# Late modulation blocks among the pool projection's chunks, transposes of the middle norms at other places, a norm of layer 0's end on ScalarE

**Profiler page.** The page is one execution under the profiler, slowest core; times in us unless marked ns, Lnnn a source line. Parts: engine busy times, 40 slices in busy tenths (PEclk is TensorE's granted clock), DMA queues, the critical chain, the costliest instruction groups (busy, mean ns, idle before and its releaser), DMA issues.

```text
span 2878.9 us, 36231 instructions
## 1 busy us (share of the span) xinstructions
PE 2692.3 (94%) x13884; PEld 2385.5 (83%) x13884; DVE 1545.4 (54%) x2148; ACT 927.2 (32%) x1411; POOL 410.4 (14%) x218
## 2 busy tenths in 40 slices
PE   5698799999999999999997799999999999999997
PEld 1387577767899999999995799977899999999996
DVE  0316688767555555555556433346555555555557
ACT  1711477745322222222224521125422222222123
POOL 0023277725000000000006000014000000000002
PEclk6789899999999999999999899999999999999999
DMA  9610100022411111111117222122411111111112
GB/s 324 254 47 7 60 1 1 1 74 81 139 44 44 44 44 44 44 44 41 39 37 250 95 59 73 41 91 74 146 45 44 44 41 39 43 30 43 36 37 80
DMA packets 170558, 196.08 MB, mean 68 GB/s; under 512 B 6665, under 2 KB 124917, under 8 KB 170479
## 3 DMA queue, kind: packets, MB, share of 16 engines
q1 hardware_dynamic: 169748, 194.33, 20.6%
q10 hardware_dynamic: 731, 0.67, 0.1%
HBM read 175.64 MB, written 19.33 MB: 68 GB/s over the span
## 4 chain that ended last, share of the span: by engine, by line
PE 79%; DVE 6%; DMA 5%; ACT 4%; POOL 3%; issue 2%; SPq 1%; ACTq 0%; POOLq 0%; DVEq 0%
PE ps L1965 47%; PE ps L2180 18%; PE ps L1930 5%; POOL p_low L773 2%; DMA late_w<-in_w_ada 2%; PE ps L1913 1%; DMA ada_w<-in_w_ada 1%; DVE small L1495 1%; DMA raw_u<-in_w_up 1%; PE ps L2113 1%; PE ps L2013 1%; ACT p_exp L1035 1%; ACT p_top L829 1%; ACT ln_u L913 1%; DVE stats L1360 1%
## 5 line engine op out<-in xcount | busy, mean ns | idle before, releaser
L1965 PE MATMUL ps<-act_b,uw 128*128 128x384 f32 x4608 | 806.9, 337 | 6.5 <-DVE uw L1326 4.3
L1965 PEld LDWEIGHTS ps<-act_b,uw 128*128 128x128 f32 x4608 | 803.0, 189 | 8.4 <-DVE uw L1326 4.6
L1965 PE MATMUL ps<-act_a,uw 128*128 128x384 f32 x3456 | 609.3, 339 | 5.2 <-DVE uw L1326 5.2
L1965 PEld LDWEIGHTS ps<-act_a,uw 128*128 128x128 f32 x3456 | 605.6, 190 | 7.6 <-DVE uw L1326 5.5
L2180 PE MATMUL ps<-dw,hh 128*128 128x512 f32 x2112 | 501.8, 397 | 8.4 <-DVE acc L1608 8.3
L2180 PEld LDWEIGHTS ps<-dw,hh 128*128 128x128 f32 x2112 | 397.4, 189 | 112.6 <-DVE acc L1608 9.3
L1608 DVE TENSOR_TENSOR acc<-acc,ps 128x512 f32<-128x512 f32 x360 | 246.5, 687 | 228.6 <-PE ps L2180 228.6
L829 ACT ACTIVATE fa<-ps 128x384 f32<-128x384 f32 (+2 forms) x176 | 67.3, 410 | 837.2 <-PE ps L1965 837.2
L1326 DVE TENSOR_TENSOR uw<-raw_u,uw 128x1024 fp32r<-128x1024 f32 x112 | 136.6, 1221 | 117.2 <-ACT uw L829 113.1
L1569 DVE TENSOR_SCALAR ft<-fa,fgrp 128x1153 f32<-128x1153 f32 x44 | 38.8, 881 | 295.8 <-ACT fa L829 285.7
L773 POOL TENSOR_TENSOR p_low<-p_exp,p_top 128x1536 fp32r<-128x1536 f32 (+1 forms) x50 | 170.6, 3412 | 93.6 <-ACT p_top L829 93.6
(11 more groups left out here) (206 smaller groups left out, 3129.2 us busy)
## 6 DMA issues: line engine op xcount, KB each, us to landing
raw_u<-in_w_up SPq DMA_DIRECT2D x88, 512.0 KB, 4.0
ada_w<-in_w_ada SPq DMA_DIRECT2D x64, 512.0 KB, 6.7
raw_d<-in_w_down SPq DMA_DIRECT2D x44, 512.0 KB, 3.7
late_w<-in_w_ada SPq DMA_DIRECT2D x32, 512.0 KB, 5.7
raw_u<-in_w_in_odd SPq DMA_DIRECT2D x20, 512.0 KB, 3.9
ln_y<-in_x_all SPq DMA_DIRECT2D x18, 512.0 KB, 5.2
xs<-ln_y SPq DMA_DIRECT2D x18, 512.0 KB, 2.6
acc<-xs SPq DMA_DIRECT2D x6, 1536.0 KB, 12.1
```

The lines of the kernel that those rows point to most:

```text
L1965: mm = pe.matmul(out, uw[:, u_slot, w, k, :], src[:, k, a, c * CH:(c + 1) * CH], start=(k, w, a) == (0, 0, 0), stop=(k, w, a) == (KD - 1, ...
```

**Timings so far.**

| | before |
|---|---|
| median time | 2880.62 us |
| time of the profiled execution | 2880.66 us |
| its span in the profile | 2878.9 us |
| TensorE matmul, busy | 2692.3 us (94%) |
| VectorE, busy | 1545.4 us (54%) |
| ScalarE, busy | 927.2 us (32%) |
| GpSimd, busy | 410.4 us (14%) |
| chain that ended last: TensorE, VectorE, DMA, ScalarE | 79%, 6%, 5%, 4% |

**Reference program.**

```python
for l in range(2):
    ada = silu(cond) @ w_ada[l] + b_ada[l]          # (1024, 6144): shifts, scales, gates
    sh1, sc1, g1, sh2, sc2, g2 = split(ada, 6)
    u = layer_norm(x) * (1 + sc1) + sh1
    if l == 0:  # one projection: q, k, v and the pool mixer's channels
        m = concat(attention(q, k, v), pool_mixer(p))
    else:       # one projection: gated conv mixer and Fourier mixer
        m = concat(conv_mixer(u), fourier_mix(u))
    x = layer_norm(alpha * x + g1 * (m @ w_out[l]), ln_g[l, 0], ln_b[l, 0])     # middle norm
    u = layer_norm(x) * (1 + sc2) + sh2
    a, g = split(u @ w_up[l], 2)
    f = (silu(conv3(a)) * g) @ w_down[l]
    x = layer_norm(alpha * x + g2 * f, ln_g[l, 1], ln_b[l, 1])                  # end of the layer
```

**Change tried.** Blocks 16 and 17 are computed at the last step of the first norm, blocks 18 to 22 each after one chunk of the pool projection, and block 23 after its last chunk. Their weights are loaded to another place in on-chip memory, and their results go to banks 6 and 7. Layer 0's end no longer holds them, and there the first norm's scale and shift go from GpSimd to ScalarE. In the middle norms the turns of tiles 3, 4 and 5 come half a projection later, those of tiles 6 and 8 one chunk later; the gain product is written back to PSUM, and the residual is added from there. The third and fourth weight units of each layer's first FFN group are loaded ahead of the middle norm's rows.

```diff
--- before.py
+++ after.py
 MIX_BANKS = (6, 7, 3)
-END_BANKS = (0, 2, 0, 2, 0, 6, 4, 6, 4)
+END_BANKS = (0, 2, 4, 0, 2, 6, 4, 6, 4)
 QL = LAT // 4
...
-    return {s: [4 + 2 * s, 5 + 2 * s] if s < 3 else [7 + s] for s in range(9)} if kind == "in" else {}
+    if kind != "in":
+        return {}
+    return {s: [4 + 2 * s, 5 + 2 * s] if s < 3 else [7 + s] if s < 9 else [16, 17] for s in range(10)}
...
 ADA_TOP = 4
-ADA_LATE = 16
+ADA_LATE = 18
+LATE_CHUNKS = {(0, 2): 18, (1, 1): 19, (2, 0): 20, (2, 2): 21, (3, 1): 22}
 LATE_SLOTS = 4
...
         ln_y = at("ln_y", [P, 3, D], F32, off_s)
-        ln_t = at("ln_t", [P, D], F32, off_s + 12288)
         ln_z = at("ln_z", [P, D], F32, off_s + 16384)
...
         ada_w = at("ada_w", [P, ADA_SLOTS, 2, 512], F32, off_b)
-        late_w = at("late_w", [P, LATE_SLOTS, 2, 512], F32, off_a + 55296)
-        late_row = [at(f"late_row{i}", [P, 512], F32, o) for i, o in enumerate((off_a + 71680, off_s + 40960))]
+        late_w = at("late_w", [P, LATE_SLOTS, 2, 512], F32, off_b + 55680)
+        late_row = [at(f"late_row{i}", [P, 512], F32, off_s + 2048 * i) for i in range(2)]
         ada_row = at("ada_row", [P, 3, 512], F32, off_s + 28672)
...
                     step(6 + j, j, None)
+                for m in ada_steps(kind).get(9, []):
+                    ada_units(m)
                 if i1 is not None:
...
             ln_loads("in", t["x_all"])
+            late_units(18)
             bias_rows(range(2, 4), 16)
...
                 d_unit(D_QKV + k, t["w_in_even"][0][k * P:(k + 1) * P, 0:AW], AW)
-                if k == 4:
+                if k == 3:
+                    late_units(19)
+                elif k == 5:
+                    late_units(20)
                     bias_rows(range(4, 6), 16)
+                elif k == 6:
+                    late_units(21)
+            late_units(22)
             for k in range(KD // 2):
+                if k == 2:
+                    late_units(23)
                 n = D_QKV + KD + k
...
                 def rest(self):
-                    with sp.Fori(0, NG - 1) as g:
+                    self.next_group(0)
+                    with sp.Fori(1, NG - 1) as g:
                         self.u(g, 2)
                         self.u(g, 3)
-                        self.u(g + 1, 0)
-                        self.dn(g + 1, 0)
-                        self.dn(g + 1, 1)
-                        self.u(g + 1, 1)
+                        self.next_group(g)
                     self.u(NG - 1, 2)
                     self.u(NG - 1, 3)
+
+                def next_group(self, g):
+                    self.u(g + 1, 0)
+                    self.dn(g + 1, 0)
+                    self.dn(g + 1, 1)
+                    self.u(g + 1, 1)
...
             mid_gains(0)
+            f.u(0, 2)
+            f.u(0, 3)
             ln_loads("mid0", t["x_all"], xs[0])
...
             sp.wait_ge(h_rdy, 3 * NF)
-            for k in range(3):
-                late_units(ADA_LATE + k)
             u_unit(U_FOUR + 1, u_source(U_FOUR + 1))
...
                 end_store(0, tile, xs[1])
-                if tile < 5:
-                    late_units(ADA_LATE + 3 + tile)
             sp.wait_ge(zt_done, 3 * NT)
...
             mid_gains(1)
+            f.u(0, 2)
+            f.u(0, 3)
             ln_loads("mid1", xs[1], xs[2])
...
                     n = NT * (2 * l + 1) + tile
-                    y, st = acc[l][:, tile, :], stats[:, tile % 4, :]
+                    y = acc[l][:, tile, :]
                     if l == 0:
-                        gp.wait_ge(rs1, n + 1)
-                        gp.tensor_scalar(y, y, st[:, 15:16], st[:, 16:17], ALU.mult, ALU.add).then_inc(norm1, 1)
                         gp.wait_ge(norm1, n + 1)
...
                     act.wait_ge(late_st[e % 2], 32 * (e // 2))
-                copy(late_row[e % 2][:], ps[:, 4 + m % 2, :]).then_inc(ada_bank, 1)
+                copy(late_row[e % 2][:], ps[:, 6 + m % 2, :]).then_inc(ada_bank, 1)
                 act.wait_ge(ada_bank, m + 4)
...
             act.wait_ge(pp_zero, 1)
-            act.wait_ge(ada_used, ADA_SLOTS + 64)
+            act.wait_ge(ada_used, ADA_SLOTS + 4 * ADA_LATE)
             for n in range(NPG):
...
                     o.then_inc(bank_free[n % 2], 1)
+                    if (n, c) in LATE_CHUNKS:
+                        late_evac(LATE_CHUNKS[n, c])
...
                     k_round(heads(kv_out[:, 0, :]))
+                    for i in range(2):
+                        act.wait_ge(late_st[i], 32 * 3)
                     kt_evac(0, LKB, 0)
...
+            late_evac(23)
             qkv_tile(0, 0, True)
...
                 act.activation(st[:, 14:15], st[:, 13:14], ACT.Sqrt, bias=eps, scale=1.0).then_inc(sd1, 1)
-                if l == 0:
-                    return
                 act.wait_ge(rs1, NT * (2 * l + 1) + tile + 1)
...
                     end_norm2(s - 3)
-                if 2 <= s < 2 + 8:
-                    late_evac(ADA_LATE + s - 2)
                 if s >= 4:
...
                         gain = ln_g[0 if s.first(0) else 1]
-                        v.tensor_tensor(ln_t[:].rearrange("p (a n) -> p a n", a=o), x, gain[:].rearrange("p (a n) -> p a n", a=o), ALU.mult).then_inc(out_evac, 1)
+                        chain(v.tensor_tensor(x, x, gain[:].rearrange("p (a n) -> p a n", a=o), ALU.mult))
+                        v.wait_ge(x_ld[slot], s.third(0) * 16 + (48 * ph_ + 16))
+                        rows = y.rearrange("p (a n) -> p a n", a=o)
+                        v.scalar_tensor_tensor(rows, rows, ALPHA, x, ALU.mult, ALU.add).then_inc(out_evac, 1)
                         v.wait_ge(out_evac, tile + (NT * im + 1))
-                        v.wait_ge(x_ld[slot], s.third(0) * 16 + (48 * ph_ + 16))
-                        chain(v.scalar_tensor_tensor(y, y, ALPHA, ln_t[:], ALU.mult, ALU.add))
                         norm_stats(y, st, 0).then_inc(stat1, 1)
...
-            def late_block(m):
+            def late_block(m, cols_=None):
                 pe.wait_ge(ada_bank, m + 2)
+                if cols_ is None:
+                    pe.wait_ge(mod_done, NT)
+                else:
+                    pe.wait_ge(cols_done, cols_)
                 for u in range(0, 4, 2):
...
                     for q in range(QUADS):
-                        mm = pe.matmul(ps[32 * q:32 * q + 32, 4 + m % 2, :], conds[:, 2 * (2 * u + q):2 * (2 * u + q) + 32], late_w[:, u + q // 2, q % 2, :],
+                        mm = pe.matmul(ps[32 * q:32 * q + 32, 6 + m % 2, :], conds[:, 2 * (2 * u + q):2 * (2 * u + q) + 32], late_w[:, u + q // 2, q % 2, :],
                                        start=u == 0, stop=u == 2)
...
                 pe.wait_ge(gate_rdy, 4 * l + 4)
-                for tile in range(2):
+                for tile in range(3):
                     ln_turn(tile, i4)
                     project(tile + 4)
-                ln_turn(2, i4)
-                project(6, lambda: ln_turn(3, i4))
-                for tile in range(4, 6):
-                    ln_turn(tile, i4)
-                    project(tile + 3)
+                ln_turn(3, i4)
+                for tile in range(7, NT):
+                    project(tile, lambda: ln_turn(tile - 3, i4))
+                first_chunk(0, 0)
                 ln_turn(6, i4)
-                first_chunk(0, 0)
                 first_chunk(1, 0)
+                first_chunk(0, 1)
                 ln_turn(7, i4)
-                first_chunk(0, 1)
+                first_chunk(1, 1)
                 ln_turn(8, i4)
-                first_chunk(1, 1)
                 first_chunk(0, 2)
...
                 if (n, c) == (1, 0):
-                    pe.wait_ge(ada_bank, 3 + 16)
+                    pe.wait_ge(ada_bank, 3 + ADA_LATE)
                 pe.wait_ge(bank_free[n % 2], 3 * (n // 2) + c + 1)
...
                     pool_chunk(n, c)
+                    if (n, c) in LATE_CHUNKS:
+                        late_block(LATE_CHUNKS[n, c], 4 if n >= 2 else None)
                 if n in (1, 3):
+                    pe.wait_ge(ada_bank, 3 + (20 if n == 1 else 23))
                     cols_mm(range(n + 1, n + 3))
+            late_block(23, 6)
...
                 if m == 0:
+                    pe.wait_ge(ada_bank, 3 + 24)
                     pe.wait_ge(pool_done, 1)
...
                     pe.wait_ge(down_added, 2 + 18 * NG)
-                elif tile == 6:
-                    pe.wait_ge(ada_bank, 3 + 24)
-                elif tile >= 2:
-                    pe.wait_ge(act_rdy, 2 * NT + tile - 1)
+                elif tile >= 3:
+                    before = max(x for x in range(tile) if END_BANKS[x] == z)
+                    pe.wait_ge(act_rdy, 2 * NT + before + 1)
                 for k in range(KD):
...
                     end_turn(tile - 4)
-                if tile >= 2:
-                    late_block(ADA_LATE + tile - 2)
...
                     pe.wait_ge(act_rdy, 2 * NT + (5, 6, 9)[c])
-                if (b, c) == (1, 0):
```

(2 more changed lines are left out.)

**After the run.** New time over old: 0.9975, so close to no change.

The changed kernel takes 2876.31 us (median of 14 runs, 2873.75 to 2877.46); the kernel before, run on the same chips, takes 2883.79 us (14 runs, 2877.31 to 2887.43). The ratio is 0.9975 with a 95% interval from 0.9967 to 0.9983: 7.2 us faster, between 4.9 and 9.5. The forecast was 2869 us, 11.6 us under the median of three runs that it started from.

The account below looks back on a forecast made before the run. The prediction took TensorE as the bound engine, standing still at three places: layer 0's end and each middle norm. End 14 plus norms 9 minus blocks 12 gave 11 us less, about 2869 us, between 2853 and 2885.

Parts of the forecast that it names:

- Layer 0's end: End of layer 0: without the eight blocks ScalarE remains, 7 to 8 us a tile in full steps; about 14 us off.
- the start and the last steps: Layer 0's end: only these were expected to shrink, about 14 us off, with full steps hardly below the old pace.
- an old pace put at 7.8 us: Layer 0's end before the change: weight loads and matmuls advance the stage by about 7.8 us a block.
- its 1.25 us per tile: Layer 0's end: the first norm adds 1.25 us to ScalarE's work, beside 2.86 us to modulate a tile.
- The blocks' price: First norm's end and pool projection: six blocks' matmuls make 14 us, two more some 2, about 4 hidden; 12 us paid.
- The middle norms: Both middle norms: later turns and weight load ahead of the gate, against longer-held PSUM; 4.5 us gained each, 9 together.
- The expected wait before the chunk that needs tile 8: Middle norms: turn 8 stands directly before that chunk, some 5 us of modulation, rounding and remainder.
- The sum: Whole kernel: 14 + 9 - 12 = 11 us less, about 2869 us; faster 0.58, same 0.30, slower 0.12.
- The way to the other side: Layer 0's end no shorter through ScalarE's longer step; 12 us paid, 9 or less gained: 2886 us; slower 0.12.

**Why the prediction was right in direction and too large.**

**The main cause.** The kernel is faster because two transfers in each layer start earlier. Loading the third and fourth weight units of each first FFN group ahead of the middle norm, and nothing else, makes it 8.6 us faster (ratio 0.9970, 0.9960 to 0.9980), about as much as the whole change's 7.2 us. In the kernel before, the third unit's load was issued at 725.74 us, behind the stores of the norm's last rows; TensorE waited 4.29 us for that unit after layer 0's norm, and the next 144 matmuls took 26.79 us. With the early loads alone it was issued at 600.23 us; the wait is 1.44 us, and the matmuls take 25.23. The middle norms' three edits together (early loads, later transposes, gain product in PSUM) made the kernel 7.8 us faster (4.9 to 10.4), no more than the loads; the gain product was not run alone.

**Where the other gain went.** The large edit, the move of the modulation blocks together with the end's first norm, gives nothing: alone it makes the kernel 4.6 us slower, ratio 1.0016 (1.0007 to 1.0025). Without the norm's move the same blocks make it 4.9 us faster (0.9983, 0.9974 to 0.9992). So the norm on ScalarE took back more than the blocks gave. The prediction had put this half at 2 us gained, 14 less 12, and both of these terms failed.

**Step by step.**

- *Layer 0's end, put at 14 us less.* This is the stretch from the last up-projection chunk to the first of the last four Fourier chunks. The prediction named the bound correctly: without the blocks ScalarE sets the pace with 7 to 8 us per tile. Measured is 7.62 us. But the 14 us was an allowance for the start and the last steps, not added up, and it was too large. The end shrank by 9.9 us between the two profiled executions (94.8 to 84.9): 3.0 us at the start up to the first modulation (31.2 to 28.2), 4.0 us over the next four steps (34.5 to 30.5) and 2.9 us in one step after them. The last steps, from the sixth modulation on, were to shrink too, and took 20.5 us in both. The full steps, expected hardly below an old pace put at 7.8 us, had taken 8.6 us. Two other profiles with the old end show it at 97.6 and 98.1 us; single loads of block weights took up to 8.91 and 8.27 us there, against 7.59 in the first. Against the mean of the three, 96.8, the gain is 12.0 us. With the norm back on GpSimd the end takes 76.2 us. The norm on ScalarE costs 8.7 us there, and the prediction, which counted its 1.25 us per tile, never asked what the end would be without it.
- *The blocks' price, put at 12 us.* It was too low. The five profiled kernels with moved blocks reach the third tile's output projection in layer 0's middle norm at 628.4 to 632.7 us, mean 630.6; the three without at 615.6 to 617.5, mean 616.5. That is 14.1 us; between the traces of the kernel before and the changed kernel it is 15.2. By the same means the two blocks at the end of the first norm hold the last tile's transposes back by 2.7 us, where 2 were put. The other six were put at 2.3 us each, 14 together, of which 4 are hidden; they cost 10.8 us among the pool chunks and 0.5 after them, not 10. The five blocks between chunks take 1.85 us each, less than the assumed 2.3; the other 1.5 of the 10.8 us aren't traced to one place. In the changed kernel the last block took 3.64 us, and it was hidden in the wait for key and value weights, as predicted.
- *The middle norms, put at 9 us.* With the twelve up-projection chunks behind them the two norms took 3.8 and 4.7 us less in the changed kernel's trace than in the one before, so 8.5; the size was right. The reasons were only half right. The expected wait before the chunk that needs tile 8, some 5 us, is there with 5.34. Part of the gain was to come from the new places of the turns (the transposes of a tile), and these bring nothing: with them put back the kernel took 2870.77 us, ratio 0.9954 (0.9939 to 0.9969), no slower than the change's 0.9975. What the turns save before tiles 3 and 4 (4.0 us) they pay at the last chunks.
- *The sum.* With the single traces it is 9.9 + 8.5 - 15.2 = 3.2 us, the difference of the two spans (2878.9 and 2875.7). With the means of the profiles at the end and at the start it is 12.0 + 8.5 - 14.1 = 6.4, near the timed 7.2. The forecast of 11 us, 14 + 9 - 12, erred in two terms, the end and the blocks' price, both to the same side.
- *The way to the other side.* It was told as ScalarE's longer step making the end no shorter. That didn't happen: the full steps shrank by 1 us each and the end by 9.9. But the end gave back less than the blocks cost, and this half of the change alone, at 2886.59 us, was slower than the kernel before at 2882.98.

**What to carry to other kernels.**

When a stage loses the transfer that paced it, list the next engine's step operation by operation before handing that engine more work: here 1.24 us of norm and the waits around it, on an engine without idle time, took back 8.7 us, more than the 4.9 that the move of eight blocks gave, while GpSimd did the same pass with its two others in 6.10 us a tile, beside ScalarE's 6.18. Look first at transfers that wait only for their place in a queue's program order; here issuing two loads per layer earlier gave about as much as the whole change. Cut all traces at the same marks: between the two profiled executions a loss of 15.2 us and gains of 9.9 and 8.5 left 3.2.

**What the runs showed of the hardware.**

VectorE's addition of residual and gain product, 128x1024, took 1224 to 2399 ns when both operands lay in SBUF, and 1220 to 1222 ns in all 18 cases when one was read from PSUM. The two groups, before and after:

```profile
L1388 DVE SCALAR_TENSOR_TENSOR ln_y<-ln_y,ln_t x18: 1224/2034/2399, 617.5 to 2016.4; 128x1024 f32<-128x1024 f32 x18
```

```profile
L1404 DVE SCALAR_TENSOR_TENSOR ln_y<-ln_y,ps x18: 1220/1220/1222, 632.7 to 2015.5; 128x1024 f32<-128x1024 f32 x18
```

The columns are minimum, median and maximum in ns. The Trainium skill, page "SBUF — State Buffer", section "SBUF: two separate sides", says that a VectorE operation with two SBUF inputs and a GpSimd operation that reads SBUF exclude each other; the spread before and its absence after agree with that, and so does each slow case: the ten that started during a GpSimd pass ended 1.08 to 1.09 us after it, the other eight took 1.22 to 1.23 us. It was worth little here: TensorE's wait before the transposes of tile 4 in layer 0's middle norm was 3.99 us with the early loads alone and 3.03 us in the changed kernel with the transposes at their old places, which also has the gain product in PSUM.

TensorE's pace after a wait differed by the granted clock. The same 48 matmuls of two up-projection chunks after layer 0's middle norm took 8.60 us after a wait of 0.18 us, at a granted clock of 1.00 (2.4 GHz throughout), and 11.12 us after a wait of 5.34 us, at 0.75 (part of the stretch at 1.2 GHz). So the new wait before them went with 2.5 us beyond its own length.
